# Gate products between the scores and the transposes of an attention step

## The edit

The gate products of group j move, on TensorE, from behind the value products of group j-2 to between the scores of group j and the transposes of group j-1. No other engine's program is touched.

```diff
@@ -1164,12 +1164,6 @@
                     ge(pe, s_ok, 2 * GROUPS[j][0])
                     for w in GROUPS[j]:
                         score(w)
-                if 1 <= j < NGR + 1:
-                    for w in GROUPS[j - 1]:
-                        p_T(w)
-                if j >= 2:
-                    for w in GROUPS[j - 2]:
-                        value(w)
                 if j < NGR:
                     for w in GROUPS[j]:
                         b, i, q = w // 16, w % 16 // 4, w % 4
@@ -1178,6 +1172,12 @@
                         if q == 0:
                             ge(pe, gate_add, 4 * b + i - 1)
                         step_T((P_GATE + q) % SPLIT, q, i, hT, KT, [bank[n % 2] for n in range(NT)])
+                if 1 <= j < NGR + 1:
+                    for w in GROUPS[j - 1]:
+                        p_T(w)
+                if j >= 2:
+                    for w in GROUPS[j - 2]:
+                        value(w)
```

## The program it belongs to

```python
proj = h @ w_in[l]
qa, ka, va, qb, kb, vb = jnp.split(proj, SPLITS, axis=-1)
oa = swa_sink_attention(...)      # 8 heads, window of 2 chunks of 64
ob = chunk_relpos_attention(...)  # 8 heads, own chunk and 8 before
ya = oa @ w_branch_a[l]
yb = ob @ w_branch_b[l]
gates = jax.nn.sigmoid(h @ w_gate[l] + b_gate[l]).reshape(b, s, N_BRANCH, D_MODEL)
merged = gates[:, :, 0, :] * ya + gates[:, :, 1, :] * yb
x = x + merged @ w_out[l]
```

## Where the time went without the edit

| what | us |
| --- | --- |
| time, median of 3 runs | 666.01 (665.39 to 668.94) |
| the profiled execution's own time | 665.92 |
| its span | 664.1 |
| TensorE busy in the span | 573.5 (86%) |
| VectorE busy | 227.8 (34%) |
| ScalarE busy | 199.7 (30%) |

### One profiled run, no edit

The page is one execution under the profiler, slowest core; times in us unless marked ns, Lnnn a source line. Parts: engine busy times, 40 slices in busy tenths (PEclk is TensorE's granted clock), DMA queues, the critical chain, the costliest instruction groups (busy, mean ns, idle before and its releaser), DMA issues.

```text
span 664.1 us, 7954 instructions
## 1 busy us (share of the span) xinstructions
PE 573.5 (86%) x2912; PEld 365.8 (55%) x2912; DVE 227.8 (34%) x520; ACT 199.7 (30%) x392; POOL 52.5 (8%) x71
## 2 busy tenths in 40 slices
PE   5999999999899999998899957999999977777730
PEld 3778888777576688787788853433333322222200
DVE  4313222445765623363625454111111111111146
ACT  6314322546655626512222430211111111111102
POOL 3300000000000000000000011100010000000045
PEclk9999999999999999998999966999999999999985
DMA  7696233100300342223499396999999999999965
GB/s 280 190 418 227 90 114 101 65 1 0 128 1 1 113 162 106 79 96 126 150 406 363 128 393 215 411 410 409 412 409 410 410 411 410 411 410 411 394 210 221
DMA packets 47332, 161.12 MB, mean 243 GB/s; under 512 B 6545, under 2 KB 7729, under 8 KB 47298
## 3 DMA queue, kind: packets, MB, share of 16 engines
q1 hardware_dynamic: 39506, 137.07, 54.1%
q0 software_dynamic: 5168, 15.21, 6.3%
q10 hardware_dynamic: 2624, 8.39, 3.2%
HBM read 149.61 MB, written 15.24 MB: 248 GB/s over the span
## 4 chain that ended last, share of the span: by engine, by line
PE 72%; DMA 14%; DVE 6%; ACT 3%; issue 2%; POOL 1%; SPq 1%; ACTq 0%; POOLq 0%; DVEq 0%
PE bank L1031 55%; DMA raw<-moe_w 12%; PE wide L1031 11%; PE bank L1143 2%; PE bank L1046 2%; DVE w_lo L690 1%; DMA y_g<-y_d,ismall 1%; DVE hidT L985 1%; PE bank L1299 1%; SPq L351 1%; DVE hid L978 1%; DVE hid L980 1%; ACT sg L639 1%; DMA xg<-h_d,ismall 1%; ACT hT_hi L494 0%
## 5 line engine op out<-in xcount | busy, mean ns | idle before, releaser
L1031 PE MATMUL bank<-raw,xT 128*64 128x512 f32 x512 | 119.1, 606 | 20.5 <-DMA raw<-moe_w 19.3
L690 DVE TENSOR_TENSOR w_lo<-raw_pre,w_hi 128x1024 fp32r<-128x1024 f32 x48 | 58.3, 1224 | 147.8 <-ACT w_hi L484 147.7
L1031 PE MATMUL bank<-w_hi,hT_hi 128*128 128x512 f32 x224 | 90.4, 403 | 2.5 <-issue 1.3
L1031 PEld LDWEIGHTS bank<-raw,xT 128*64 128x64 f32 x512 | 35.6, 139 | 101.0 <-issue 64.2
L484 ACT ACTIVATE w_hi<-raw_pre 128x1024 fp32r<-128x1024 f32 x50 | 52.4, 1058 | 127.8 <-PE bank L1031 93.8
L1031 PE MATMUL bank<-w_lo,hT_hi 128*128 128x512 f32 x224 | 87.9, 392 | 0.0
L1031 PE MATMUL bank<-w_hi,hT_lo 128*128 128x512 f32 x224 | 87.6, 391 | 0.0
L1031 PE MATMUL wide<-raw,hidT 128*64 128x512 f32 x256 | 58.5, 599 | 8.3 <-DVE hidT L985 8.3
L978 DVE TENSOR_TENSOR hid<-bank,sg 128x256 f32<-128x256 f32 x16 | 6.8, 425 | 131.4 <-ACT sg L639 131.4
L1031 PEld LDWEIGHTS bank<-w_hi,hT_hi 128*128 128x128 f32 x224 | 42.3, 189 | 14.2 <-issue 5.7
L1031 PEld LDWEIGHTS bank<-w_hi,hT_lo 128*128 128x128 f32 x224 | 42.3, 189 | 9.2
(11 more groups left out here) (195 smaller groups left out, 710.6 us busy)
## 6 DMA issues: line engine op xcount, KB each, us to landing
raw<-moe_w SPq DMA_DIRECT2D x192, 512.0 KB, 15.6
raw_pre<-pre_w SPq DMA_DIRECT2D x50, 512.0 KB, 3.3
y_d<-y_sb ACTq DMA_DIRECT2D x32, 192.0 KB, 5.8
y_d<-zeros POOLq DMA_DIRECT2D x1, 4608.0 KB, 27.3
x<-x_in SPq DMA_DIRECT2D x4, 512.0 KB, 5.4
biasB<-diag_d SPq DMA_DIRECT2D x1, 2048.0 KB, 25.1
x<-x_in POOLq DMA_DIRECT2D x2, 1024.0 KB, 7.6
h_d<-h ACTq DMA_DIRECT2D x4, 512.0 KB, 8.1
```

The costliest lines, as they stand in the source:

```text
L690: dve.tensor_tensor(w_lo[s][:, :], raw_pre[s][:, :], w_hi[s][:, :].bitcast(f32), ALU.subtract).then_inc(lo_done, 1)
L1031: return pe.matmul(dst, lhsT, rhs, start=first, stop=last)
```

## Timing with the edit

Run time stayed within half a per cent, up by 0.48%.

The changed kernel took 669.39 us (median of 21 runs, 665.93 to 673.43), the kernel before 666.54 us (21 runs, 663.12 to 669.36). The ratio is 1.0048, with a 95% interval of 1.0029 to 1.0067: slower by 0.48%, which is about 3.2 us by the ratio and 2.85 us between the medians.

What follows compares the result with a forecast made beforehand. The prediction took TensorE to bound the attention stage. It summed 1.8 us (group 8) + 1.8 us (group 9) - 0.3 us (start) = +3.3 us, so 666.0 + 3.3 = 669.3 us, range 667.0 to 671.5.

Steps and rivals of the forecast that it cites:

- wait of group 8's gate products: Attention stage, group 8: transposes and value products filling the gap go behind it, adding about 1.8 us to 1.34 us.
- wait of group 9's gate products: Attention stage, group 9: w_hi behind the transposes' evacuation and w_lo behind later scores add another 1.8 us to 1.12 us.
- scores waited for at the start: Start of the attention stage: about 0.3 us of waiting for normalised scores can go.
- wait of the last transposes: End of the attention stage: the 1.16 us wait stays, as scores, weight splits and normalising keep their order on VectorE.
- cheaper switches: Attention stage, TensorE: cheaper switches between kinds of products, 0.2 us in each of 20 groups; not in the sum.
- TensorE bounds the stage, and the softmax is already hidden: Attention stage: TensorE's waits chain almost without a break, so softmax on VectorE and ScalarE leaves nothing to remove in steady state.
- The gate products can't start sooner after their scores: Groups 8 and 9: VectorE makes w_lo only after that group's scores; the 1.83 us of work filling each gap goes behind.
- ScalarE's high parts stand behind the evacuation of the transposes: Group 9: ScalarE's w_hi pair, at 169.51, stands behind evacuating transposes that now follow the gate products; part of another 1.8 us.
- the forecast's other half: Group 9: w_lo, two in 2.35 us on VectorE, still follows the later scores; part of another 1.8 us.
- the way to the other side: Strongest counter-case, whole kernel: cheaper switches and gaps partly made up by DMA give about 663 us; faster had chance 0.06.
- The stages behind start that much later: Behind the attention stage: later stages start +3.3 us later, since the next weights are asked for by this stage's end.
- made up by DMA later: Behind the attention stage: the two gaps are partly recovered by DMA, within the counter-case of about 663 us; no separate size.

## Afterwards

### Why the forecast came out, and which of its terms were missing

**Main cause, measured.** The gate products of groups 8 and 9 need new weights, whose low parts VectorE makes only after it has read the same group's scores. With the gate products directly behind the scores, TensorE idles there for 3.17 and 2.96 us instead of 1.34 and 1.12 us, and the idling brings its granted clock down to 1.2 GHz for about 3 us each time. Applied to these two groups alone, the new order made the kernel slower: 670.28 us against 666.78 us, and the attention stage 6.17 us longer. Everywhere but in these two groups it made it faster: 663.42 us, and the stage 2.74 us shorter. The change as a whole took 669.39 us against 666.54 us; in the stage, where it can be read part by part, +3.64 us is near the sum of the two, +3.43 us.

The forecast was 669.3 us, and 669.39 us came out, 0.48% above the kernel before and so just inside the 0.5% within which the forecast put 0.46 of its chances. That the number was hit so closely is in part luck: the sum behind it had the waits right, and lacked two other terms that almost cancel.

| term, us in the attention stage | forecast | measured |
| --- | --- | --- |
| wait of group 8's gate products | +1.8 | +1.83 (1.34 to 3.17) |
| wait of group 9's gate products | +1.8 | +1.84 (1.12 to 2.96) |
| scores waited for at the start | -0.3 | about -0.3 |
| wait of the last transposes | 0 | +0.15 (1.16 to 1.31) |
| lower clock behind the waits | none | +3.15 |
| cheaper switches, 0.15 to 0.16 in 19 groups | none | about -2.9 |
| sum | +3.3 | about +3.8; the stage itself shows +3.64 |

The lower clock is the difference between the stages with the gaps empty and filled. The switches are priced by the period of two groups, and counted as if groups 8 and 9 ran at full clock.

- *TensorE bounds the stage, and the softmax is already hidden.* Right. Hardly any wait for normalised scores was there to remove: the opening of the stage, up to the third group's scores, went from 8.66 us (122.66 to 131.32) to 8.21 us (123.52 to 131.73), of which 0.15 us is the cheaper switch and the rest the wait.
- *The gate products can't start sooner after their scores, so the transposes and value products that filled the gap go behind it.* Right to the hundredth: 4.10 and 3.87 us from scores to gate products in both kernels. When VectorE made those low parts ahead of its scores, the waits fell to 1.12 and 1.93 us, and the kernel took 663.9 us.
- *In the second of the two groups ScalarE's high parts stand behind the evacuation of the transposes.* Half right. They did move, from 169.51 to 175.07 us, but the low parts started only at 177.21 us, when VectorE was through with its scores and with `oT_lo`. High parts were not what ended that wait; the forecast's other half, low parts that follow the later scores, was. High parts did it only once VectorE's order had been changed.
- *No term for the clock.* This is a step that failed: the forecast treated an idle microsecond of TensorE as costing one microsecond. With 23 products put into the two gaps, whose results nobody reads, the clock stayed at 2.4 GHz, the waits for the weights were as long, and the stage was 3.15 us shorter (kernel 666.5 us, level with before). The Trainium skill, page "TensorE: Matmul & The Clock Gate", Part 1, says that the clock's default state is throttled and that activity releases the throttle; the traces agree, with 0.50 granted behind the two idle gaps and 1.00 with the same gaps filled.
- *Cheaper switches on TensorE were named as the way to the other side, not counted.* Leaving them out is the other step that failed, as they were real: in the chain of waits eight transposes took 0.87 us behind gate products and 1.02 us behind scores, and six took 0.66 and 0.81 us. A period of two groups fell from 11.23 to 10.92 us. The forecast priced them at 0.2 us in 20 groups. That makes 669.3 - 4.0 = 665.3 us, and the further 2.3 us down to its 663 us, made up by DMA later, had no figure.
- *The stages behind start that much later.* In line with the times: +3.64 us in the stage and about +3.2 us in the whole. But what lies behind the stage is not constant. In the six profiled executions, whose program is the same there, it takes 432.8 to 438.8 us. Part of that is the clock: two waits of 2.23 us stand there in each, and from the end of the stage to a block of transposes of `h` that all have, an execution took 147.99 us where the clock fell behind neither, 149.52 us where it fell behind one, and 150.83 to 151.42 us in the four where it fell behind both. The changed kernel had both falls, as the kernel before, and its 3.0 us more behind the stage lie mostly later (287.33 against 284.71 us); their cause stays open.

Two more things stay open. One is why the switches are cheaper in the new order. The scores work on 64 rows in float32 and the gate products on 128 rows in fp32r, and no run changed one of these alone. The other is what decides whether the clock falls behind a gap: its length alone does not.

### What to carry to other kernels

When independent work that fills a pipeline is moved ahead, look first at the steps in which that work is itself not ready: here the attention stage gained 2.74 us from the groups where it was, and lost 6.17 us in the two where it was not. Price an idle gap of TensorE twice, as the time it idles and as the clock behind it. Two gaps of 3 us cost 3.15 us more together, and a gap of 1.9 us in the same place cost only itself; but no safe length follows from that, as waits of 2.23 us later in the kernel were followed by a fall in 9 of 12 cases. Compare a stage inside the traces before the whole times, as such falls elsewhere can hide or mimic a gain of 3 us. And a new order can be given to the groups that profit from it alone: with the old one kept in groups 8 and 9 the kernel took 663.42 us, 0.5% less than before.

### What the hardware showed that was not expected

- Two idle gaps of TensorE of 3.17 and 2.96 us, amid otherwise dense work, were each followed by about 3 us of granted clock 0.50. The fall can come late: in the profiled execution of the change the first six gate products behind the first gap still began 0.23 to 0.30 us apart, and the last ones 0.43 us; behind the second gap all six ran at full pace, and the six transposes behind them took 1.28 us instead of 0.66. In the kernel with the new order in two groups only, the very first product behind the gap was slow (0.76 us instead of 0.47).
- Gaps of 1.93, 1.34 and 1.12 us in the attention stage were followed by no such fall. Two waits of 2.23 us between blocks of transposes, some 75 and 102 us behind the stage, were followed by one in 9 of 12 cases (six profiled executions, two waits each): the same wait in the same program can bring the fall or not.
- With 128x128 float32 transposes between fp32r products of 128 rows and value products, and the float32 scores of 64 rows behind these, a group cost 0.15 us less than with the transposes behind the scores.
